# Four-quarter inverse steps and new engine orders in the middle stage of an eight-core attention and RWKV7 block

## The chip, the cores and the metric

The kernel runs on all eight cores of one Trainium2 chip. Each core computes 64 of the 512 tokens and recomputes what these need of the earlier ones, so the cores never exchange data; each reads its weights from HBM itself. The metric is the device time of the slowest core in microseconds. Before the change it is 382.12 us, the median of three runs (380.93 to 382.93).

## The reference

One layer of a hybrid block on x of 512 tokens by 1024 features, with 16 meta tokens in front (528 tokens in all). Everything is float32. What bears on the change:

```
u = rms_norm(h) @ w_in                     # q, k, v of attention; r, k, v, xw, xa, xg of RWKV7; two gates
o_sb = stick_breaking_attention(q, k, v)   # z = qk/8; weights = exp(log_sigmoid(z) - sums of softplus(z) of later keys)
o_rw = rwkv7_time_mix(...)                 # S = S*w + sa (kk*a)^T + v k^T;  y = S r   (token by token, 8 heads of 64)
merged = sigmoid(gate_sb) * (o_sb @ w_branch_sb) + sigmoid(gate_rw) * (o_rw @ w_branch_rw)
h = h + rms_norm(merged @ w_out)
h = h + rms_norm((silu(f @ w_ffn_gate) * (f @ w_ffn_up)) @ w_ffn_down)     # f = rms_norm(h), 2816 wide
```

## The kernel before

Every engine runs its own list of steps; semaphores join them. There are three stages.

**Projections**, up to about 121 us. 17 units of 128 columns of the input weight (`ORDER`, `N_IN` = 17) are loaded by `load_unit` into four `raw` buffers, split by ScalarE and VectorE into a high and a low part (two buffers each) and multiplied with the tokens. The last unit is multiplied in the middle stage (steps V0 to V3).

**The middle stage**, from 121 to 291 us, follows orders written out by hand: `ORDER_PE` for TensorE, and one each for ScalarE, VectorE and GpSimd. A token such as `i2.W3` is a kind, a number and a step:

- `s0` to `s8` (seq): the recurrence in nine chunks of 64 tokens. F makes the products inside a chunk, T0 to T2 turn its operands, Z (with Z1) applies the state, SA the inverse, S renews the state. Chunk c needs the state of chunk c - 1.
- `i0` to `i4` (inv): the inverse of a triangular 64 by 64 matrix per head, for two chunks at a time (i4 for one). A makes the matrix; then five levels follow, each W (TensorE), w (ScalarE copies it), Y (TensorE), x (VectorE writes the masked part) and t (VectorE turns it, in blocks of 32 by 32). s0.SA and s1.SA need i0.x5, and so on.
- `o0` to `o7` RQ and `o0.XG`: this core's own r, q and gate input; `a0`: the attention from the scores Q01, Q23 over the sums C3 to C0 and CM to the product O; `g0` to `g15` G: the two gates; `b0` to `b3` SB: the branch of the attention; `v2`, `v3`: the last values; `p0`: the end of the time mix.

A matmul of `heads` works on 64 rows and 64 columns, a quarter of the array, on pair p and head hd. `one(bnk, c0, n, moved, p, term, ...)` picks the quarter: the rows it reads are those of head hd, turned over for pairs 2 and 3 where the term's first number is 1, and the rows that it writes are turned over for pairs 2 and 3 where `moved` is 1. Where just one of the two is 1, four matmuls in a row stand in four quarters; where both are 0 they stand in two. The steps of the sequence have one of them at 1, the inverse none. A matmul in float32 is two records in the trace.

**The tail**, from 291 us: the other branch, the output projection and the feed-forward layer, 82 units of weights.

The stream of a core's own weights joins the last two stages: `N_OWN` = 111 loads of 512 KB (16 of them 384 KB), issued by SP in one order by `load_own` (L470 to L494), each into a buffer of `ring` once the buffer's last user is done (`own_used`). Load number n is RQ0 to RQ7, XG, G0 to G15 (9 to 24), SB (25 to 28), RW, OUT, FFN and DOWN in this order. The ring starts with one buffer of its own, loaded once u is 4, and 14 that are free when the projections end (SP waits for `w_used` of all 17 units at L510). `more` adds buffers: the halves of four chunk tensors once s3.Z has read chunk 3, nine of the attention's after O, and the other halves after s7.Z:

Of the kernel before, what the change touches and what calls it, by code (L numbers as in the profile page):

```python
# [116 lines left out]
i0.A s0.F i0.W1 s0.T0 v2.VT i0.Y1 s0.T1 v3.V0 i0.W2 s0.T2 v3.V1 i0.Y2 s1.F s0.Z1 s0.Z v3.V2 i0.W3 s1.T0 s1.T1 v3.V3  # L117
i0.Y3 s1.T2 i0.W4 v3.VT s2.F i0.Y4 o0.RQ i0.W5 o1.RQ i0.Y5 o2.RQ i1.A s0.SA o3.RQ s0.S i1.W1 o4.RQ i1.Y1 s1.Z1 s1.Z
o5.RQ i1.W2 s1.SA s2.T0 o6.RQ i1.Y2 s2.T1 s1.S o7.RQ i1.W3 s2.T2 o0.XG i1.Y3 s3.F s2.Z1 s2.Z i1.W4 s3.T0 o0.TR s3.T1
i1.Y4 o0.TQ s3.T2 i1.W5 a0.QM i1.Y5 a0.Q01 i2.A s2.SA a0.Q23 s2.S i2.W1 s3.Z1 s3.Z i2.Y1 s3.SA s4.F i2.W2 s3.S i2.Y2  # L120
s4.T0 s4.T1 i2.W3 s4.T2 i2.Y3 a0.C2 i2.W4 a0.C3 s5.F i2.Y4 s4.Z1 s4.Z i2.W5 a0.C1 i2.Y5 s5.T0 a0.C0 i3.A s5.T1 s4.SA
s5.T2 a0.CM i3.W1 s4.S i3.Y1 s5.Z1 s5.Z i3.W2 s5.SA i3.Y2 a0.O i3.W3 s6.F g0.G i3.Y3 s6.T0 s5.S g1.G i3.W4 s6.T1
s6.T2 g2.G i3.Y4 s7.F s6.Z1 s6.Z g3.G i3.W5 s7.T0 s7.T1 g4.G i3.Y5 s7.T2 g5.G i4.A s6.SA s8.F s8.RK g6.G i4.W1 s6.S
i4.Y1 g7.G s7.Z1 s7.Z i4.W2 s8.RB g8.G i4.Y2 s7.SA s8.T2 i4.W3 g9.G i4.Y3 s7.S i4.W4 g10.G p0.BONUS p0.UP i4.Y4
g11.G s8.Z1 s8.Z g12.G i4.W5 g13.G i4.Y5 g14.G g15.G s8.SA b0.SB s8.OUT1 s8.OUT b1.SB p0.VAR b2.SB p0.SPREAD b3.SB
# [13 lines left out]
s3.v o0.x a0.mmin i1.x5 i2.aab i2.t0 s2.decay i2.x0 s2.s a0.min i2.x1 s3.decay i2.t1 s4.aak s3.s i2.x2 i2.t2 a0.max
a0.mmax a0.u1 i2.x3 s4.v i2.t3 a0.s2 a0.u0 a0.um a0.s3 s5.aak i2.x4 i2.t4 a0.s1 i2.x5 a0.s0 i3.aab i3.t0 s4.decay  # L140
i3.x0 a0.sm s5.v s4.s i3.x1 i3.t1 s5.decay i3.x2 i3.t2 s6.aak i3.x3 i3.t3 s5.s s6.v i3.x4 i3.t4 s7.aak i3.x5 s7.v
i4.aab i4.t0 s6.decay i4.x0 s6.s i4.x1 i4.t1 s8.aak s8.arb s8.ark i4.x2 s7.decay i4.t2 s8.v i4.x3 i4.t3 s7.s p0.bonus
i4.x4 i4.t4 p0.shift p0.gain i4.x5 p0.gated p0.recip p0.norm p0.out
# [1437 lines left out]
```

## Time and profile before

| what | us |
|---|---|
| median of the runs | 382.12 |
| the profiled execution | 381.7 |
| its span on the slowest core | 379.9 |
| spans of the eight cores | 372.5 to 379.9 |
| TensorE busy | 341.1 (90%) |
| TensorE weight loads busy | 247.6 (65%) |
| VectorE busy | 175.9 (46%) |
| ScalarE busy | 128.8 (34%) |
| GpSimd busy | 58.3 (15%) |

The span runs from the first to the last instruction of the slowest core; the time also holds what lies around it. Busy time is a union, so pipelined matmuls are not counted twice. The chain of work that ended last puts 51% of the span on TensorE, 20% of it in the units of own weights (L1178) and 19% in the quarter matmuls (L1203), and 7% on DMA.

### The profile page before, as it was taken

Reading aid. Unit: us, or ns where it says so; the run is one execution under the profiler, and the core shown is the slowest. Engines: PE = TensorE matmul, PEld = TensorE weight load, DVE = VectorE, ACT = ScalarE, POOL = GpSimd, SP = SyncE. Lnnn points to the kernel's source line nnn. Section 1 sums busy time; section 2 is a strip of 40 time slices with the busy share of each in tenths; the row PEclk is TensorE's granted clock in tenths of the full one; section 3 lists DMA queues with packets and bytes.
Section 4 is the critical chain, followed back from the end, with each engine's and each line's share of the span. In section 5 each row is a group of like instructions: output and inputs, shape, how many; then the busy total and the mean of one; then the engine's idle time right before and its main releaser. Section 6 shows DMA issues by size and latency. Waiting matters only on the chain.

```text
span 379.9 us, 10080 instructions; the slowest of 8 cores (372.5 to 379.9 us)
## 1 busy us (share of the span) xinstructions
PE 341.1 (90%) x4546; PEld 247.6 (65%) x4546; DVE 175.9 (46%) x263; ACT 128.8 (34%) x204; POOL 58.3 (15%) x74
## 2 busy tenths in 40 slices
PE   6899999999997897796997999788899999999872
PEld 6799999999997796364886668555554453334210
DVE  1988687979777223232275946224433130111001
ACT  4933283838475123011247242113224021101020
POOL 0040425161636311100112100110000000000000
PEclk9899999999999699899899999999999999999999
DMA  7994313131000006999506000698999999999991
GB/s 171 297 308 140 106 58 110 58 112 55 2 0 3 2 3 182 311 347 333 218 3 215 11 4 3 207 322 334 281 315 293 324 341 299 305 314 325 333 368 49
DMA packets 30587, 70.88 MB, mean 187 GB/s; under 512 B 3536, under 2 KB 14928, under 8 KB 30544
## 3 DMA queue, kind: packets, MB, share of 16 engines
q1 hardware_dynamic: 30544, 70.24, 57.5%
q8 instruction: 36, 0.59, 0.6%
q14 instruction: 7, 0.06, 0.1%
HBM read 69.96 MB, written 0.26 MB: 185 GB/s over the span
## 4 chain that ended last, share of the span: by engine, by line
PE 51%; DMA 7%; issue 4%; DVE 2%; ACT 1%; SPq 0%; DVEq 0%
PE psum L1178 20%; PE psum L1203 19%; DMA b_t<-in_w_down 5%; DMA own_w_projections<-in_w_own 2%; PE psum L1107 2%; PE psum L1326 2%; PE psum L1392 1%; PE psum L1381 1%; PE psum L1185 1%; ACT w_inv L704 1%; PE psum L1329 1%; PE psum L1238 1%; PE psum L1337 1%; PE psum L1395 1%; PE psum L1418 1%
## 5 line engine op out<-in xcount | busy, mean ns | idle before, releaser
L1107 PE MATMUL psum<-h_hi,w_hi 128*128 128x264 f32 x272 | 59.1, 299 | 4.7 <-DVE h_lo L837 4.4
L1107 PE MATMUL psum<-h_lo,w_hi 128*128 128x264 f32 x272 | 56.4, 289 | 0.0
L1107 PE MATMUL psum<-h_hi,w_lo 128*128 128x264 f32 x272 | 56.1, 288 | 0.0
L1107 PEld LDWEIGHTS psum<-h_hi,w_hi 128*128 128x128 f32 x272 | 43.5, 193 | 8.3 <-DVE w_lo L824 3.6
L1107 PEld LDWEIGHTS psum<-h_lo,w_hi 128*128 128x128 f32 x272 | 43.3, 193 | 0.0
L1107 PEld LDWEIGHTS psum<-h_hi,w_lo 128*128 128x128 f32 x272 | 43.1, 192 | 0.0
L704 ACT ACTIVATE w_inv<-psum 128x512 f32<-128x512 f32 (+1 forms) x25 | 13.9, 555 | 55.4 <-PE psum L1203 55.4
L1203 PE MATMUL psum<-x_inv,aab 64*64 64x64 f32 x704 | 26.2, 221 | 6.2 <-issue 2.4
L824 DVE TENSOR_TENSOR w_lo<-w_raw,w_hi 128x1024 fp32r<-128x1024 f32 x17 | 23.2, 1364 | 17.7 <-ACT w_hi L626 17.6
L1203 PEld LDWEIGHTS psum<-x_inv,aab 64*64 64x64 f32 x704 | 22.8, 134 | 13.1 <-DVE x_inv L929 3.4
L932 DVE COPY_PREDICATED x_inv<-byte_masks,psum 128x512 f32<-128x512 uint8 (+1 forms) x20 | 13.5, 674 | 37.1 <-PE psum L1203 37.1
L626 ACT ACTIVATE w_hi<-w_raw 128x1024 fp32r<-128x1024 f32 x17 | 17.9, 1055 | 32.3 <-PE psum L1107 26.9
L1203 PE MATMUL psum<-w_inv,xt 64*64 64x64 f32 x576 | 23.3, 231 | 4.8 <-issue 3.4
L1203 PEld LDWEIGHTS psum<-w_inv,xt 64*64 64x64 f32 x576 | 20.4, 144 | 10.7 <-issue 5.0
L1178 PE MATMUL psum<-own_w_projections,f_t 128*64 128x512 f32 (+1 forms) x96 | 19.6, 550 | 0.0
L812 ACT ACTIVATE act_t<-psum 128x512 f32<-128x512 f32 (+1 forms) x3 | 1.7, 561 | 46.4 <-PE psum L1185 46.4
L1178 PE MATMUL psum<-own_w_projections,h_own 128*64 128x512 f32 x56 | 15.1, 618 | 0.0
L935 DVE STREAM_TRANSPOSE xt<-x_inv 128x512 f32<-128x512 f32 x20 | 14.2, 708 | 0.5
L1178 PEld LDWEIGHTS psum<-own_w_projections,f_t 128*64 128x64 f32 x96 | 6.7, 137 | 11.2 <-issue 11.0
L882 DVE RECIPROCAL rnorm<-ksq 128x528 f32<-128x528 f32 x4 | 13.8, 3453 | 0.1
L610 POOL TENSOR_TENSOR b_t<-b_t,p_chunk 128x256 f32<-128x256 f32 x8 | 5.0, 627 | 51.1 <-PE psum L1203 50.8
L1091 DVE TENSOR_TENSOR z_tok<-psum,gain_last 128x512 f32<-128x512 f32 x1 | 0.7, 691 | 25.5 <-ACT squares L791 25.5
(300 smaller groups left out, 577.8 us busy)
## 6 DMA issues: line engine op xcount, KB each, us to landing
own_w_projections<-in_w_own SPq DMA_DIRECT2D x40, 512.0 KB, 12.0
own_w_attention<-in_w_own SPq DMA_DIRECT2D x18, 512.0 KB, 8.6
w_raw<-in_w_a SPq DMA_DIRECT2D x17, 512.0 KB, 3.9
own_w_attention<-in_w_down SPq DMA_DIRECT2D x9, 512.0 KB, 11.8
own_w_projections<-in_w_ffn SPq DMA_DIRECT2D x10, 384.0 KB, 9.3
own_w_projections<-in_w_down SPq DMA_DIRECT2D x7, 512.0 KB, 18.1
x_feat<-in_xt_in SPq DMA_DIRECT2D x8, 264.0 KB, 8.0
own_w_start<-in_w_own SPq DMA_DIRECT2D x3, 512.0 KB, 9.4
```

The costliest lines, as they stand in the source:

```text
L610: g.tensor_tensor(t, t, pcb, ALU.mult).then_inc(mix_pool, 1)
L626: s_.activation(w_hi[u % SPL][:], raw[u % RAW][:], ACT.Copy).then_inc(w_hi_done, 1)
L704: s_.activation(ww[:, :, 0:m, :], sides(IB, 0, m), ACT.Copy).then_inc(mix_act, 1)
L824: v_.tensor_sub(w_lo[u % SPL][:], raw[u % RAW][:], w_hi[u % SPL][:].bitcast(F32)).then_inc(w_split, 1)
L882: v_.reciprocal(rnorm[:], ksq[:]).then_inc(prep_dve, 1)
L932: v_.copy_predicated((x_t if j == LAST else xx)[:, :, 0:m, :], mask, sides(IB, 256, m)).then_inc(mix_dve, 1)
L935: v_.transpose(blocks(x_t), blocks(xx)).then_inc(mix_dve, 1)
L1107: mm = t_.matmul(o, w[:, k * P:(k + 1) * P], xs[:, k, c0:c1], start=(k == 0 and i == 0), stop=(k == KT - 1 and i == 2))
L1178: mm = t_.matmul(psum[64 * h:64 * h + 64, b, 0:w].rearrange("p (a n) -> p a n", a=2), lhs, in_slot(n)[:, h], start=first, stop=last)
L1185: mm = t_.transpose(psum[:, b, i * P:(i + 1) * P], src[:, i * P:(i + 1) * P], ident)
L1203: mm = t_.matmul(psum[rows(p, hd, moved), bnk + p // 2, o0:o0 + n], w(k, p), m(k, p), start=first, stop=last, skip_group_check=True)
L1326: t_.matmul(psum[64 * i:64 * i + 64, 4, :], h_own[:, n, 1 - i:OWN + 1 - i], w[:, 0:512], start=(n == 0), stop=(n == KT - 1))
```

## The change

Matmuls of A and Y (but for the last level) write turned over for pairs 2 and 3, those of W read turned over, so that each step uses four quarters. The matrices of the second side then lie turned over in `aab` and `x_inv`, and a turn t becomes three instructions: one for the first side and one for each head of the second, which moves it across the lanes. The old t0, which writes the first level's mask, is now called m0; a real t0 follows x0. There are four buffers `xt` in the place of two, the new ones over `v_late` and `norm_scale`. All orders of the middle stage are new: among others O stands behind i2.Y2, all RQ and XG ahead of i1.W1, and the gates among the levels from i2.W3 on. Own weights no longer have a buffer of their own from the start; the first six go into the raw buffers when their last unit is split, and into the two split buffers of unit 15 when that is used. The chunk buffers come at load 25, two buffers of `kT` after Q23 and seven others after O at load 31, the last halves at load 50. On VectorE and ScalarE the gate's gain, UP and the second sigmoid move; the last set of the square root on ScalarE goes. New lists are shown in full for TensorE; those of before stand in the code above.

```diff
-LAST_FROM = 45
+CHUNKS_AT, SCORES_AT, LAST_FROM = 25, 31, 50
...
+i0.A s0.F v2.VT i0.W1 v3.V0 i0.Y1 v3.V1 i0.W2 v3.V2 v3.V3 i0.Y2 s0.T0 s0.T1 s0.T2 i0.W3 v3.VT i0.Y3 s1.F s0.Z1 s0.Z
+i0.W4 o0.RQ i0.Y4 o1.RQ i0.W5 o2.RQ i0.Y5 o3.RQ i1.A o4.RQ o5.RQ o6.RQ o7.RQ o0.XG i1.W1 o0.TQ s1.T0 i1.Y1 s1.T1 s1.T2
+o0.TR i1.W2 s0.SA a0.QM i1.Y2 a0.Q01 i1.W3 s0.S s2.F i1.Y3 s1.Z1 s1.Z i1.W4 a0.Q23 i1.Y4 s2.T0 s2.T1 s2.T2 i1.W5 s1.SA
+i1.Y5 s1.S i2.A i2.W1 s3.F s2.Z1 s2.Z i2.Y1 s3.T0 s2.SA s3.T1 s3.T2 a0.C3 a0.C2 a0.C1 a0.C0 i2.W2 a0.CM i2.Y2 s2.S
+s4.F a0.O i2.W3 g0.G i2.Y3 g1.G i2.W4 s3.Z1 s3.Z i2.Y4 s4.T0 s4.T1 s3.SA g2.G s3.S i2.W5 g3.G i2.Y5 s4.T2 g4.G i3.A
+s4.Z1 s4.Z s5.F g5.G s4.SA i3.W1 s5.T0 s4.S s5.T1 s5.T2 i3.Y1 g6.G i3.W2 g7.G i3.Y2 s6.F s5.Z1 s5.Z i3.W3 g8.G i3.Y3
+g9.G i3.W4 s6.T0 s6.T1 s5.SA s6.T2 i3.Y4 s5.S g10.G i3.W5 g11.G i3.Y5 s7.F g12.G i4.A g13.G g14.G s7.T0 s7.T1 i4.W1
+s7.T2 s6.Z1 s6.Z i4.Y1 g15.G i4.W2 s8.F s6.SA s8.RK s8.RB i4.Y2 s6.S i4.W3 i4.Y3 s7.Z1 s7.Z i4.W4 s7.SA s8.T2 i4.Y4
+s7.S p0.UP i4.W5 s8.Z1 s8.Z i4.Y5 p0.BONUS s8.SA b0.SB s8.OUT1 s8.OUT b1.SB p0.VAR b2.SB p0.SPREAD b3.SB
...
+v2.vo v2.vk i0.w1 i0.w2 v3.vo s0.bh s0.kh i0.w3 v3.vk s0.z i0.w4 i0.w5 o0.uqx i1.w1 o0.xT o0.ur o0.q s1.bh o0.rT i1.w2
+a0.zm s1.kh s0.sa o0.sg a0.z0 i1.w3 a0.mexp a0.z1 i1.w4 a0.mln a0.z3 a0.z2 s2.kh s1.z i1.w5 s1.sa s2.bh a0.exp a0.ln
+i2.w1 s2.z s2.sa s3.bh s3.kh i2.w2 a0.w a0.wm a0.o i2.w3 i2.w4 s3.z s3.sa i2.w5 s4.kh s4.bh s4.z s4.sa i3.w1 s5.bh
+s5.kh i3.w2 g0.sig s5.z i3.w3 i3.w4 s5.sa s6.kh s6.bh i3.w5 i4.w1 s7.kh s6.z s7.bh g1.sig i4.w2 s6.sa p0.set i4.w3
+s7.z i4.w4 s7.sa i4.w5 s8.z s8.sa p0.square p0.root
...
+i0.m0 i0.aab i0.x0 i0.t0 s0.aak i0.x1 i0.t1 i0.x2 i0.t2 s0.v i0.x3 i0.t3 s1.aak i0.x4 i0.t4 i0.x5 i1.m0 i1.aab i1.x0
+i1.t0 o0.xd o0.x i1.x1 i1.t1 s0.decay o0.rd i1.x2 i1.t2 a0.mmin s1.v o0.r s0.s i1.x3 i1.t3 s2.aak o0.rk a0.mmax i1.x4
+i1.t4 a0.min i1.x5 s1.decay s1.s i2.m0 i2.aab i2.x0 i2.t0 s2.v s3.aak a0.max s2.decay a0.u1 a0.s3 a0.u0 a0.um a0.s2
+i2.x1 i2.t1 a0.s1 a0.s0 s3.v a0.sm i2.x2 i2.t2 s2.s s4.aak i2.x3 i2.t3 i2.x4 i2.t4 s3.decay s3.s i2.x5 s4.v i3.aab
+i3.m0 i3.x0 s5.aak i3.t0 s4.decay s4.s i3.x1 i3.t1 s5.v i3.x2 i3.t2 s6.aak i3.x3 i3.t3 s5.decay i3.x4 i3.t4 s5.s s6.v
+i3.x5 s7.aak i4.m0 i4.aab i4.x0 i4.t0 i4.x1 s7.v i4.t1 s6.decay s8.aak i4.x2 i4.t2 s8.arb s6.s i4.x3 i4.t3 s8.ark
+s7.decay s8.v i4.x4 s7.s i4.t4 p0.gain i4.x5 p0.bonus p0.shift p0.gated p0.recip p0.norm p0.out
...
+i0.ident v2.vs i1.ident s0.kp s0.bp v3.vs i3.ident i2.ident s1.bp s1.kp o0.q2 s2.bp s2.kp o0.rt a0.mask i4.ident s3.kp
+s3.bp s4.kp s4.bp s5.kp s5.bp s6.bp s6.kp s7.bp s7.kp
...
-        xt = [batch(f"xt{i}") for i in range(2)]
+
+        def instead(name, at_):
+            return nc.alloc_sbuf_tensor_at(name, [P, 2, 4, C], F32, offset=at_)
+
+        xt = [batch(f"xt{i}") for i in range(2)] + [instead("xt2", v_late_at), instead("xt3", rs_tok_at)]
...
-        early = slots_in("start", cursor[0], end)
-        early_slots = len(early)
-        ring = early + slots_in("projections", free_a, free_a + 4096 * late_slots)
+        last_in = [max(u for u in range(N_IN) if u % RAW == i) for i in range(RAW)]
+        was_raw = [(f"split{last_in[i]}", free_a + 4096 * i) for i in sorted(range(RAW), key=last_in.__getitem__)]
+        ring = [s for since, at_ in was_raw for s in slots_in(since, at_, at_ + 4096)]
+        for i in sorted(range(SPL), key=lambda i: (i - N_IN) % SPL):
+            for first in (RAW, RAW + SPL):
+                at_ = free_a + 4096 * (first + i)
+                ring += slots_in(f"used{N_IN - SPL + (i - N_IN) % SPL}", at_, at_ + 4096)
+        early_slots = RAW + SPL
+        ring += slots_in(f"used{N_IN - 1}", free_a + 4096 * (RAW + 2 * SPL), free_a + 4096 * late_slots)
 
 
         more = {
-            W_GATE_SB + len(ring): [(f"chunk{C0_4}", t[:, :, 0:4 * C]) for t in (at, bt, kt, vv)],
-            W_GATE_SB + len(ring) + 4: slots_in("attention", att_at, att_end) + slots_in("attention", zs_at, zs_end),
+            CHUNKS_AT: [(f"chunk{C0_4}", t[:, :, 0:4 * C]) for t in (at, bt, kt, vv)],
+            SCORES_AT: slots_in("scores", att_at, vtok_at) + slots_in("attention", vtok_at, att_end) + slots_in("attention", zs_at, zs_end),
             LAST_FROM: [(f"chunk{C1_4}", t[:, :, 4 * C:8 * C]) for t in (at, bt, kt, vv)],
...
-                elif since == "projections":
-                    sp.wait_ge(w_used, N_IN)
+                elif since.startswith("split"):
+                    sp.wait_ge(w_split, int(since[5:]) + 1)
+                elif since.startswith("used"):
+                    sp.wait_ge(w_used, int(since[4:]) + 1)
+                elif since == "scores":
+                    sp.wait_ge(mix_pe, upto(MIX_PE, "att", 0, "Q23"))
...
-                if u >= 4 and n < early_slots:
-                    load_own(n)
-                    n += 1
+            for n in range(early_slots):
+                load_own(n)
+            n = early_slots
...
-                    if n >= 2:
-
-                        for e in BATCHES[n - 2]:
+                    if n >= 4:
+
+                        for e in BATCHES[n - 4]:
                             pool.wait_ge(mix_pe, upto(MIX_PE, "seq", e, "SA"))
-                    g.tensor_copy(xt[n % 2][:].rearrange("p b m n -> p (b m) n"),
+                    elif n == 2:
+                        pool.wait_ge(mix_pe, upto(MIX_PE, "value", PAIRS - 1, "VT"))
+                    g.tensor_copy(xt[n % 4][:].rearrange("p b m n -> p (b m) n"),
...
+            def side_of(t, lanes, b, m):
+                return t[lanes, b, 0:m, :].rearrange("p m n -> p (m n)")
...
-                    elif s == "t0":
+                    elif s == "m0":
...
-                        v_.transpose(blocks(x_t), blocks(xx)).then_inc(mix_dve, 1)
+                        v_.transpose(side_of(x_t, slice(0, P), 0, m), side_of(xx, slice(0, P), 0, m))
+                        for hd in range(2):
+                            ins = v_.transpose(side_of(x_t, head(hd), 1, m), side_of(xx, head(1 - hd), 1, m))
+                        ins.then_inc(mix_dve, 1)
...
-                            mm = heads(IB, 2 * C * e, C, 0, [(0, chunk(bt), chunk(at))])
+                            mm = heads(IB, 2 * C * e, C, 1, [(0, chunk(bt), chunk(at))])
...
-                            mm = heads(IB, 2 * C * e, C, 0, [(0, of_batch(aab, e), of_batch(xx, e))])
+                            mm = heads(IB, 2 * C * e, C, 0, [(1, of_batch(aab, e), of_batch(xx, e))])
...
-                            mm = heads(IB, 256 + 2 * C * e, C, 0, [(0, of_batch(w, e), of_batch(m, e))])
+                            mm = heads(IB, 256 + 2 * C * e, C, int(j != LAST), [(0, of_batch(w, e), of_batch(m, e))])
```

## Rows read from the trace of the kernel before

**Rows 1.** The page: span, and the DMA share in 40 slices.

```profile
span 379.9 us, 10080 instructions; the slowest of 8 cores (372.5 to 379.9 us)
...
DMA  7994313131000006999506000698999999999991
```

**Rows 2.** Stretches: length, busy us of PE, PEld, DVE, ACT, POOL; clock, DMA, GB/s.

```profile
121.00:238.10 117.10, 101.94 (x2329) 80.54 (x2331) 51.01 (x96) 33.88 (x65) 17.03 (x29) 0.94 0.41 133
238.10:291.30 53.20, 46.32 (x962) 27.65 (x962) 18.19 (x44) 13.97 (x30) 2.49 (x4) 1.00 0.91 297
291.30:355.00 63.70, 63.55 (x334) 26.00 (x334) 10.59 (x17) 8.55 (x16) 0.00 (x0) 1.00 1.00 317
355.00:373.00 18.00, 13.57 (x61) 3.48 (x57) 0.00 (x0) 1.98 (x3) 0.00 (x0) 1.00 0.89 312
373.00:379.90 6.90, 1.45 (x6) 0.48 (x6) 1.55 (x3) 0.95 (x3) 0.00 (x0) 0.91 0.17 38
```

**Rows 3.** Waits of SP: queue and line, whom for, us in total, times, longest.

```profile
SPq L510 <- PE psum L1107: 52.4, 1, 52.4
SPq L488 <- PE psum L1418: 34.4, 1, 34.4
```

**Rows 4.** Timeline of SP, 196 to 250 us: start, us, line, DMA, count.

```profile
203.05 0.64 SPq L488 DMA_DIRECT2D v_t<-in_w_own  x1
238.14 5.64 SPq L488 DMA_DIRECT2D own_w_attention<-in_w_own  x9
```

**Rows 5.** The chain that ended last: start us, us, what, records.

```profile
145.22 8.82 DMA own_w_projections<-in_w_own
...
237.48 0.61 PE psum L1418 x16
...
242.20 1.01 PE psum L1178 x4
...
354.99 17.95 DMA b_t<-in_w_down
```

**Rows 6.** Timeline of TensorE, three steps: start, us, line, records.

```profile
190.22 1.15 PE L1203 MATMUL psum<-x_inv,aab 64*64 64x64 f32 x32
...
263.33 0.68 PE L1203 MATMUL psum<-w_inv,xt 64*64 64x64 f32 x16
...
284.56 0.46 PE L1203 MATMUL psum<-z_st,xt 64*64 64x64 f32 x16
```

**Rows 7.** Waits of TensorE from 121 to 238.1 us.

```profile
PE psum L1326 <- DMA own_w_projections<-in_w_own: 3.4, 1, 3.4
PE psum L1203 <- issue: 3.0, 3, 1.5
PE psum L1203 <- DVE x_inv L929: 2.3, 2, 2.2
PE psum L1337 <- issue: 2.2, 1, 2.2
```

**Rows 8.** The page: the queue that carries instructions.

```profile
q8 instruction: 36, 0.59, 0.6%
```

**Rows 9.** Groups by shape, ScalarE and VectorE, 120:292 us: busy, mean ns.

```profile
L704 ACT ACTIVATE w_inv<-psum 128x512 f32<-128x512 f32 x20 | 11.9, 597 | 46.7 <-PE psum L1203 46.7
L716 ACT ACTIVATE z_st<-psum 128x256 f32<-128x256 f32 x9 | 3.4, 383 | 20.7 <-PE psum L1203 20.7
...
L762 ACT ACTIVATE softplus<-softplus 128x2048 f32<-128x2048 f32 x1 | 1.9, 1911 | 0.0
...
L766 ACT ACT_TABLE_LOAD x1 | 1.3, 1283 | 0.0
...
L935 DVE STREAM_TRANSPOSE xt<-x_inv 128x512 f32<-128x512 f32 x20 | 14.2, 708 | 0.5
L932 DVE COPY_PREDICATED x_inv<-byte_masks,psum 128x512 f32<-128x512 uint8 x16 | 11.7, 732 | 33.0 <-PE psum L1203 33.0
...
L922 DVE TENSOR_TENSOR aab<-psum,consts 128x512 f32<-128x512 f32 x4 | 2.8, 692 | 6.1 <-PE psum L1203 6.1
```

More of the change, by code:

```diff
@@ L116 @@
 ORDER_PE = order("""
[L117 to L125, printed above, removed]
+i0.A s0.F v2.VT i0.W1 v3.V0 i0.Y1 v3.V1 i0.W2 v3.V2 v3.V3 i0.Y2 s0.T0 s0.T1 s0.T2 i0.W3 v3.VT i0.Y3 s1.F s0.Z1 s0.Z
@@ L131 @@
-a0.z2 i2.w1 s3.z a0.exp s3.sa i2.w2 a0.ln a0.mln i2.w3 s4.bh s4.kh i2.w4 s4.z i2.w5 a0.w s4.sa s5.bh s5.kh i3.w1
-a0.wm s5.z i3.w2 s5.sa a0.o i3.w3 i3.w4 s6.bh s6.kh s6.z i3.w5 s7.bh s7.kh s6.sa i4.w1 g0.sig i4.w2 s7.z o0.sg s7.sa
-i4.w3 i4.w4 s8.z i4.w5 p0.set s8.sa p0.square p0.root g1.sig p1.set
+v2.vo v2.vk i0.w1 i0.w2 v3.vo s0.bh s0.kh i0.w3 v3.vk s0.z i0.w4 i0.w5 o0.uqx i1.w1 o0.xT o0.ur o0.q s1.bh o0.rT i1.w2
+a0.zm s1.kh s0.sa o0.sg a0.z0 i1.w3 a0.mexp a0.z1 i1.w4 a0.mln a0.z3 a0.z2 s2.kh s1.z i1.w5 s1.sa s2.bh a0.exp a0.ln
@@ L134 @@
+i2.w1 s2.z s2.sa s3.bh s3.kh i2.w2 a0.w a0.wm a0.o i2.w3 i2.w4 s3.z s3.sa i2.w5 s4.kh s4.bh s4.z s4.sa i3.w1 s5.bh
+s5.kh i3.w2 g0.sig s5.z i3.w3 i3.w4 s5.sa s6.kh s6.bh i3.w5 i4.w1 s7.kh s6.z s7.bh g1.sig i4.w2 s6.sa p0.set i4.w3
+s7.z i4.w4 s7.sa i4.w5 s8.z s8.sa p0.square p0.root
 """)
 ORDER_DVE = order("""
-i0.aab i0.t0 s0.aak i0.x0 i0.x1 i0.t1 s0.v i0.x2 s1.aak i0.t2 i0.x3 i0.t3 s1.v s2.aak i0.x4 i0.t4 i0.x5 i1.aab i1.t0
-s0.decay i1.x0 s0.s i1.x1 i1.t1 s1.decay i1.x2 i1.t2 s1.s s2.v i1.x3 s3.aak i1.t3 o0.rd i1.x4 o0.r i1.t4 o0.xd o0.rk
@@ L139 @@
[L139 to L143, printed above, removed]
+i0.m0 i0.aab i0.x0 i0.t0 s0.aak i0.x1 i0.t1 i0.x2 i0.t2 s0.v i0.x3 i0.t3 s1.aak i0.x4 i0.t4 i0.x5 i1.m0 i1.aab i1.x0
@@ L213, in build @@
         sg = sb("sig_xg", [P, OWN])
+        v_late_at = cursor[0]
         v_late = sb("v_late", [P, T])
+        rs_tok_at = cursor[0]
         rs_tok = sb("norm_scale", [P, T])
@@ L235, in build @@
         kT = sb("kT", [P, PAIRS, T])
+        vtok_at = cursor[0]
         vtok = sb("v_tok", [P, QB, 512])
@@ L918, in _ @@
                     mask = sides_of(bytes_[:, j * C:j * C + C], m)
-                    x_t = xt[n % 2]
+                    x_t = xt[n % 4]
                     if s == "aab":
@@ L927, in _ @@
                     elif s == "x0":
-                        dve.wait_ge(mix_dve, last_of(MIX_DVE, "inv", n, ("t0", "aab")))
+                        dve.wait_ge(mix_dve, last_of(MIX_DVE, "inv", n, ("m0", "aab")))
                         v_.transpose(blocks(xx), blocks(x_t)).then_inc(mix_dve, 1)
@@ L1029, in _ @@
                     if s == "gain":
+                        dve.wait_ge(mix_pe, upto(MIX_PE, "post", 0, "UP"))
                         for p in range(PAIRS):
@@ L1303, in _ @@
                         pe.wait_ge(mix_dve, upto(MIX_DVE, "inv", b, f"x{LAST}"))
-                        mm = heads(SB_, C_Z, C, 1, [(0, of_batch(xt[b % 2], e), whole(z_st))])
+                        mm = heads(SB_, C_Z, C, 1, [(0, of_batch(xt[b % 4], e), whole(z_st))])
                     if s == "OUT1":
@@ L1430, in _ @@
                         pe.wait_ge(gup_in, 16)
+                        pe.wait_ge(mix_dve, last_of(MIX_DVE, "seq", LAST_C, ("v", "aak", "ark", "arb")))
                         pe.wait_ge(mix_act, upto(MIX_ACT, "own", 0, "sg"))
```

6 lines of the change are left out of this document (1 added, 5 removed).

## The prediction

> **What bounds the kernel now.** I read the page first [rows 1]; one of its 40 slices is 9.5 us. The DMA line is 0 from slice 11 to 15 (95 to 143 us), 9 in slices 17 to 19 (152 to 181 us), nearly 0 from slice 23 to 25 (209 to 238 us) and 8 or 9 from slice 27 (247 us) to the end. So two stretches wait on something other than bytes, and the last third moves bytes without a pause. The stretches [rows 2] say the same with numbers: from 291.3 to 355 us TensorE is busy 63.55 of 63.7 us and the DMA engines at a share of 1.00; from 355 to 373 us TensorE has 13.57 us of work in 18. The chain of waits [rows 5] names what it waits for there: the last weight, landed 17.95 us after 354.99, at 372.94. The end is therefore the end of the weight stream plus what follows it, 379.9 - 372.9 = 7.0 us. When the stream starts is told by the waits of SP [rows 3]: 52.4 us until the last unit of the projections is used (L510), and 34.4 us until the product O of the attention (L1418). The timeline of SP [rows 4] gives the restart: nothing is issued between 203.7 and 238.14 us, where O ends (237.48 + 0.61, [rows 5]). From there 83 of the 111 weight loads remain (numbers 28 to 110: the attention's buffers come at W_GATE_SB + 15 + 4) and take 372.94 - 238.14 = 134.8 us, 1.62 us each. So what moves the end is the time of O, and the middle stage ahead of it: 117.1 us from 121.0 to 238.1, of which TensorE is busy 101.94 at a granted clock of 0.94 [rows 2].
>
> **The change, part by part.**
>
> *Four quarters.* A step of the inverse whose matmuls stay in two quarters takes 0.68 us for 8 products (16 records) and 1.15 us for 16 [rows 6]: 8 more cost 0.47 us, and 0.21 us is the last one running out. A step of the sequence that uses four quarters takes 0.46 us for 8 [rows 6], so 0.25 us without the run-out. Packing gives back 0.22 us for each 8 products. Ahead of O the new order has 24 full steps of 16 products that are packed (A, W1 to W4 and Y1 to Y4 of i0; A, W1 to W5, Y1 to Y4 of i1; A, W1, Y1, W2, Y2 of i2; Y5 stays in two quarters) and one half step: 24 x 0.44 + 0.22 = 10.8 us.
>
> *The order.* O now stands behind i2.Y2 instead of i3.Y2. Eleven full steps go behind it (i2.W3 to Y5, i3.A to Y2), 11 x 0.94 = 10.3 us, and of the sequence 320 records (s3's SA, S, Z1, Z; s4 but for F; s5 but for S) at 0.25 us for 16, 5.0 us, with 0.5 us for the pauses between Z1 and Z: 15.8 us together. No step comes from behind O to before it.
>
> *Early weights.* The wait for the second RQ weight, 3.4 us on TensorE [rows 7], goes: six weights are asked for while the projections still run, when the DMA line is at 1 or 0 [rows 1], and RQ6, RQ7 and XG are asked for when V3 is used. The chain has 8.82 us from that issue to the landing [rows 5], and five RQ steps plus a batch's end lie ahead of RQ6, so I cost this at nothing; without that cover it is the same 3.4 us again. The early loads queue on SP behind all loads of the projections, so they delay none.
>
> *Added waits.* i2.ident on GpSimd waits for v3.VT; behind it stand s1.bp and s1.kp, which s1.T0 needs only after XG, so nothing. UP waits for s8's aak, ark and arb, and the gain for UP; behind UP stands i4.W5, and the gain is needed only after OUT: nothing, or the 0.4 us of one such VectorE step.
>
> *Small ends.* TensorE is idle 15.2 us ahead of O [rows 2]. Of this 3.4 is the weight, 5.2 is idle time labelled issue [rows 7], and 6.6 are ends on DVE, ScalarE and POOL. I take the 6.6 as gone with the old order and count new ones. i2.A and i2.W1 now stand side by side, so aab 0.69, m0 0.73, x0 0.71 (as a turn) and the run-out 0.21 lie bare: 2.3 us [rows 9]. After i1.Y5 x5 takes 0.73 and only S covers it: 0.5. The first W1 waits 2.2 us today [rows 7]; VT in front of it leaves 1.3. Six places in i0 to i2 have less filler than the 0.60 us of ScalarE's copy or the 0.73 us of DVE's [rows 9]: 6 x 0.4 = 2.4. On ScalarE exp and ln (1.91 us each [rows 9]) stand in front of i2.w1 and table loads of 1.28 us between the copies: six loads ahead of O (sg, mexp, mln, exp, ln, w) where there are two today; most fall where ScalarE waits anyway; I take 3.5 us as seen by TensorE (none if all fall in idle time; 4 x 1.28 + 1.91 = 7.0 if none does). O waits for exp of the scores with its table load: 1.5. Sum 11.5 us.
>
> *Clock.* At 0.94 over 117.1 us, 7.0 us are lost to the lower level [rows 2]. With the load wait gone I take half of it as gone: 3.5 us (bounds 0 and 7).
>
> *Transposes.* A turn of 128x512 takes 708 ns [rows 9]; now it is three, of 128, 64 and 64 lanes, on half the columns, and there is a t0 more in each batch. No row shows a half turn. ScalarE's copy of 128x256 takes 0.38 where one of 128x512 takes 0.60 [rows 9]; by that each of the three is 0.4, 1.2 us; bounds 0.75 and 2.1. Between x and the next Y lie W 0.47 + 0.21 and the copy 0.60 = 1.28 us, which hide 1.2. At 2.1 each, about five levels ahead of O are bare by 0.8 us: 4 us more.
>
> **The sum.** 117.1 - 10.8 - 15.8 - 3.4 - 6.6 - 3.5 + 11.5 = 88.5 us, so O ends at 209.5. Loads 23 and 24 then wait for the first two gate products, and the stream is whole from s3.Z on, when the chunk buffers come free (W3, Y3, W4 at 0.5 each, two gate products of 1.01 [rows 5], Z1 and Z 1.0: 4.5 us): 214.0. From there 86 loads remain, three more than today since the ring has a buffer less and the attention's come later in the list: 134.8 + 3 x 1.65 = 139.8 us, last landing 353.8. With 7.0 behind it the span is 360.8, and with 381.7 - 379.9 = 1.8 us around it **362.6 us**, beside 381.7 for the profiled execution and 382.12 for the median of before. TensorE alone would not be the end: O to the last SB product is 53.2 today [rows 2]; plus 15.8 that came over, less 8.8 of packing (15 full and 10 half steps), 60.2, so 269.7; then 63.7 + 13.6 + 6.9 of [rows 2], 353.9 of span, 7 us below the stream. Gains behind O are thus hidden; those before it count in full.
>
> The idle time labelled issue [rows 7] I read as instruction fetches held up beside the weights: a queue of instructions moved 36 packets in the span [rows 8]. I keep its 5.2 us, since more of the middle stage now runs beside loads. The Trainium skill, Runtime: NRT & Kernel Launch, Instruction fetch mechanics, has the fetch of the next 16 KiB mostly hidden behind issue; by that rule the term would be 0 and the time 357. The idle time of [rows 7] speaks against it here.
>
> Of the table loads the rows show 1283 ns each and one in front of ln right after exp. The Trainium skill, ScalarE: Activation LUTs, What ACT_TABLE_LOAD costs, adds a drain of about 1.38 us to every switch; an estimate by that page, with three of the six loads on the path, is 4.1 us more, 367. No row here shows the drain.
>
> **Rivals.**
> 1. *Packing buys nothing on the path.* Each level is matmul, copy, matmul, select, and copy (0.60) and select (0.73) stay as they are, so the shorter matmul uncovers them or the three turns. For it: both stand in every level [rows 9]. Against: TensorE is busy 101.9 of 117.1, so filler is there. O then ends 10.8 us later and TensorE's own end comes 19.6 later (353.9 + 19.6 + 1.8): 375.
> 2. *Stalls go with the order.* The fetch is hidden (5.2) and half of the new ends (5.7) too: 362.6 - 10.9 = 352. TensorE's own end moves with it, to 345.
> 3. *The stream restarts no earlier.* SP issues in order: load 23 waits for the first gate product, so behind O, where today loads 24 to 27 are out by 203.7 us [rows 4] ahead of O. If the chain of the attention (six table loads, exp and ln in front of i2.w1, w) holds O at 238.1, 86 loads start at 242.6: 382.4 + 7.0 + 1.8 = 391. It decides from an O that ends after 229. For it: from the scores to O a chain runs over POOL, DVE and ScalarE, and exp, ln and w alone are 3 x (1.91 + 1.28) = 9.6 us of it [rows 9]. Against: Q23, where it starts, comes earlier in the work of TensorE, behind i1.W4 and no longer behind i2.A.
> 4. *It does nothing*: O at 229, three loads more eat the rest: 382.
>
> **Chances.** The forecast 0.52 (its own range 355 to 369), rival 1 0.18, rival 2 0.15, rival 3 0.07, rival 4 0.04, and 0.04 for a time below 348. The range 348 to 376 leaves out some 0.15. About 0.5% is what a measurement of this kernel tells from no change; faster by more 0.89, within 0.04, slower 0.07.
>
> **What would show it.** Right: the inverse's full steps at 0.69 us; no wait for a weight in L1326; O's end near 209; SP's longest wait on L1418 shorter, and no pause of DMA from 215 us; the last landing 7 us before the end with a DMA share near 1 from there on. Wrong: steps that still take 1.15 us; idle time ahead of L704's copies; ACT_TABLE_LOAD in front of w_inv; a last weight that TensorE does not wait for.

## The result and the profile after

The changed kernel takes **378.15 us** (375.77 to 378.47), the kernel before 382.52 us beside it: a ratio of 0.987, 95% interval [0.982, 0.992]. A later measurement gave 378.87 us and 0.991 [0.987, 0.994]. A median is of all runs; a ratio leaves out those in a slower state that some executions of any version fall into. So the change is faster by some 4 us, about 1%, where 19.5 were forecast; 362.6 is far off and 378.15 lies above the upper end of the range (376).

The page of the profiled execution (378.07 us; its slowest core is core 4), the span and the two lines of DMA in 40 slices:

```profile
span 376.3 us, 10134 instructions; the slowest of 8 cores (365.0 to 376.3 us)
...
DMA  6983313122232269970000399977186999999991
GB/s 163 313 276 113 111 58 107 63 68 88 71 111 78 93 161 324 322 262 3 3 2 2 83 275 322 375 241 224 35 310 185 327 325 313 288 310 341 322 417 49
```

A slice is 9.4 us. The stream does restart earlier than in [rows 1], from slice 23 (207 us). But it doesn't run through: at slice 29 (263 to 273 us) it is down to 35 GB/s. The forecast had no pause after 215 us.

Stretches of the same core: us, then busy us of PE, PEld, DVE, ACT and POOL, granted clock, DMA share, GB/s. The cuts are the end of O, the end of the SB products, a point just ahead of the last wait, and the last landing:

```profile
121.00:210.40 89.40, 74.94 (x1660) 55.52 (x1663) 51.40 (x106) 34.20 (x57) 17.85 (x28) 0.89 0.39 126
210.40:288.20 77.80, 60.58 (x1636) 38.23 (x1638) 37.13 (x90) 18.74 (x42) 3.72 (x6) 0.91 0.73 234
288.20:352.00 63.80, 63.65 (x332) 26.04 (x334) 10.48 (x17) 7.34 (x14) 0.00 (x0) 1.00 1.00 318
352.00:369.40 17.40, 14.51 (x59) 3.90 (x55) 0.00 (x0) 1.98 (x3) 0.00 (x0) 0.90 0.88 338
```

Beside [rows 2]: O ends at 210.4, not 238.1, so 27.7 us earlier, as forecast (209.5). But the stretch from O to the last SB product takes 77.8 us, where 53.2 stood before and 60.2 were forecast. From there on next to nothing has changed. The gain was made ahead of O and given back right behind it.

TensorE's waits in these two stretches: line, whom for, us in total, times, longest.

```profile
PE psum L1229 <- issue: 5.3, 5, 1.8
PE psum L1229 <- DVE x_inv L951: 2.2, 1, 2.2
...
PE psum L1229 <- issue: 15.6, 9, 3.9
PE psum L1229 <- DVE xt L959: 0.6, 1, 0.6
```

TensorE's lines are shifted by 26 against [rows 7]. The weight wait ahead of RQ is gone. Behind O there is one wait that counts, and it is not one for another engine: 15.6 us in nine pieces, up to 3.9 us each, labelled issue, which means that the profile shows nothing that TensorE waited for.

The chain that ended last, its long pieces behind O (start us, us, what):

```profile
223.85 2.91 issue
...
230.43 3.27 issue
...
236.92 3.93 issue
...
274.98 1.94 issue
...
280.67 1.90 PE psum L1204 x4
...
352.80 16.54 DMA own_w_used<-in_w_down
```

280.67 is the first SB product, which I call b0 from here on. The last line is the last weight, as in [rows 5]. SP's timeline shows why b0 matters (start, us, line, DMA, count):

```profile
249.87 10.13 SPq L505 DMA_DIRECT2D own_w_used<-in_w_own  x5
270.18 0.55 SPq L505 DMA_DIRECT2D a_t<-in_w_own  x1
270.77 0.63 SPq L505 DMA_DIRECT2D b_t<-in_w_own  x1
...
272.80 1.14 SPq L505 DMA_DIRECT2D own_w_used<-in_w_own  x2
282.62 0.55 SPq L505 DMA_DIRECT2D a_t<-in_w_own  x1
```

Nothing is issued from 260.0 to 270.18 (load 50 waits for the buffers of the second chunk group, free at s7.Z) and from 273.9 to 282.62 (load 56 waits for the buffer that the first SB product reads). So the ring is full, and the 55 loads that remain wait for b0.

One core is not the kernel, so the table has means over the eight cores of the profiled execution of each run: end of O, start of b0, last landing and span, in us; idle time labelled issue ahead of O and from O to the last SB product; time lost to the lower clock in the same two stretches; and the ratio to the kernel before. E1 to E10 are the experiments.

| run | O | b0 | landing | span | issue | clock loss | ratio |
|---|---|---|---|---|---|---|---|
| before | 233.6 | 279.9 | 368.8 | 375.9 | 5.1 + 5.1 | 3.6 + 1.3 | 1 |
| changed | 205.9 | 273.1 | 364.6 | 371.7 | 5.4 + 12.1 | 6.8 + 5.8 | 0.987 |
| E1 no stream behind O | 205.9 | 257.3 | 390.4 | 397.4 | 5.8 + 2.4 | 6.4 + 0.6 | one run |
| E2 three in flight | 206.9 | 272.6 | 364.5 | 371.6 | 5.4 + 11.1 | 7.9 + 5.5 | 0.984 |
| E3 unpacked | 206.2 | 274.3 | 367.6 | 374.6 | 1.6 + 8.1 | 1.3 + 2.8 | 0.994 |
| E4 packed, old orders | 235.4 | 281.5 | 371.8 | 379.1 | 7.8 + 7.6 | 11.8 + 2.9 | 1.001 |
| E5 no early weights | 211.9 | 279.2 | 371.7 | 378.8 | 7.4 + 13.0 | 8.9 + 5.1 | 1.003 |
| E6 early weights alone | 228.4 | 275.6 | 365.2 | 372.3 | 3.0 + 5.2 | 2.5 + 2.1 | 0.986 |
| E7 b0 held back | 205.1 | 278.3 | 368.1 | 375.1 | 5.5 + 12.1 | 6.0 + 6.2 | 0.995 |
| E8 two loads shifted | 205.9 | 276.2 | 366.2 | 373.2 | 5.8 + 13.4 | 6.6 + 9.1 | 0.990 |
| E9 five loads early | 207.6 | 272.3 | 362.1 | 369.1 | 6.9 + 10.5 | 7.9 + 5.5 | 0.987 |
| E10 one more buffer | 207.3 | 273.6 | 362.3 | 369.2 | 6.6 + 11.6 | 7.9 + 6.0 | 0.979 |

The first two rows hold the puzzle: O is 27.7 us earlier, b0 6.8 us, the landing 4.2 us.

### The profile page after: what moved, and what is told of

Same layout as the page of the kernel before. It is cut to its first block and busy times, and to the rows that moved or that the text cites. A ratio compares the mean times of both kernels' runs of the same rounds, so it can differ in the third digit from the quotient of the medians.

```text
span 376.3 us, 10134 instructions; the slowest of 8 cores (365.0 to 376.3 us)
## 1 busy us (share of the span) xinstructions
PE 330.0 (88%) x4546; PEld 234.6 (62%) x4546; DVE 195.0 (52%) x318; ACT 131.6 (35%) x205; POOL 60.2 (16%) x74
## 5 line engine op out<-in xcount | busy, mean ns | idle before, releaser
L1229 PE MATMUL psum<-x_inv,aab 64*64 64x64 f32 x704 | 19.5, 235 | 11.1 <-issue 8.4
L1229 PEld LDWEIGHTS psum<-x_inv,aab 64*64 64x64 f32 x704 | 15.1, 143 | 18.7 <-issue 10.0
L959 DVE STREAM_TRANSPOSE xt<-x_inv 64x256 f32<-64x256 f32 (+1 forms) x50 | 20.7, 413 | 0.7
L1229 PEld LDWEIGHTS psum<-w_inv,xt 64*64 64x64 f32 x576 | 11.4, 143 | 5.5 <-ACT w_inv L723 2.7
L1229 PE MATMUL psum<-w_inv,xt 64*64 64x64 f32 x576 | 14.1, 234 | 0.7 <-DVE xt L959 0.6
L1204 PE MATMUL psum<-own_w_used,f_t 128*64 128x512 f32 (+1 forms) x68 | 14.2, 550 | 0.0
L1229 PE MATMUL psum<-s_st,a_t 64*64 64x64 f32 x144 | 11.2, 260 | 2.8 <-issue 1.9
L629 POOL TENSOR_TENSOR b_t<-b_t,p_chunk 128x256 f32<-128x256 f32 x8 | 6.9, 862 | 37.5 <-PE psum L1229 37.2
L1204 PE MATMUL psum<-own_w_used,h_own 128*64 128x512 f32 x48 | 12.7, 615 | 0.0
```

Of the source, the lines that this page charges most:

```text
L629: g.tensor_tensor(t, t, pcb, ALU.mult).then_inc(mix_pool, 1)
L959: ins = v_.transpose(side_of(x_t, head(hd), 1, m), side_of(xx, head(1 - hd), 1, m))
L1204: mm = t_.matmul(psum[64 * h:64 * h + 64, b, 0:w].rearrange("p (a n) -> p a n", a=2), lhs, in_slot(n)[:, h], start=first, stop=last)
L1229: mm = t_.matmul(psum[rows(p, hd, moved), bnk + p // 2, o0:o0 + n], w(k, p), m(k, p), start=first, stop=last, skip_group_check=True)
```

## The experiments

### E1 and E2: is it the weights that run beside TensorE?

The forecast let the stream run through the stretch behind O. E1 keeps it out: load 25 waits for s7.Z, so hardly a weight is moved in that stretch. E2 lets it run with at most three loads in flight.

```
                 if n == 25:                                    # E1
+                    sp.wait_ge(mix_pe, upto(MIX_PE, "seq", 7, "Z"))
+                if 23 <= n <= 55:                              # E2
+                    sp.wait_ge(*own_landed(n - 3))
```

E1:


> The changed kernel with load 25 held until s7.Z, so that from some 220 us to s7.Z no weight is in flight; the stream starts late and the whole gets slower (400 us or more), which is not the question. Theory: the long idle times labelled issue between g4 and s7.Z (2.9, 3.3 and 3.9 us) go, less than 3 us of issue in all between O and s7.Z where it is 13.7 now, and O to s7.Z takes 45 to 50 us where it is 59.8. Rival (fetching itself is too slow for packed steps): at least 9 us of issue stay there, and O to s7.Z stays above 55 us.

E2:


> The changed kernel, but for loads 23 to 55 SP waits until the load three before has landed, so that at most three weights are in flight while the middle stage runs behind O; the tail is left alone. Theory (fetches of TensorE's instructions stand behind the weights in flight, and the deeper the queue, the longer they take): idle time labelled issue behind O falls from 15.6 us to 8 or less, O to the last SB product from 77.8 us to 66 to 70, and the time from 378 to 366 to 372. Rival (the packed steps use up their instructions faster than any fetch brings them, whatever is in flight): 15.6 us stays within 2 us and the time stays at 376 to 381.

The slowest core of E1, its stretch from O (208.1) to the last SB product (268.9):

```profile
208.10:268.90 60.80, 55.84 (x1636) 35.53 (x1638) 37.96 (x91) 18.63 (x42) 3.73 (x6) 0.98 0.27 75
```

The first waits of TensorE in it:

```profile
PE psum L1231 <- issue: 1.7, 2, 1.4
PE psum L1206 <- DMA k_t<-in_w_own: 0.8, 1, 0.8
```

And the page's DMA parts for 208 to 254 us, in 40 slices of 1.15 us:

```profile
GB/s 0 0 110 328 61 342 68 18 14 0 0 7 14 0 0 14 0 0 0 14 0 0 14 0 0 14 0 0 0 14 7 0 0 14 0 0 0 14 0 0
```

The same 1636 matmuls as in the changed kernel take 60.8 us instead of 77.8, close to the forecast's 60.2, with 2.2 us of issue (1.7 and 0.5 at another line) and a clock of 0.98. The lone 7s and 14s are instruction fetches (14 GB/s over 1.15 us is 16 KB, and two instruction queues have nine and two packets in 215 to 254 us): they go on at their pace, and without weights beside them they hold TensorE up by next to nothing. So the dense steps alone are not the cause; the weights beside them are. E2 took 376.04 us, ratio 0.984 [0.978, 0.989], with 11.1 us of issue behind O: a short queue doesn't help. On its slowest core it moves 232 GB/s in that stretch, where the changed kernel moves 234. So how many loads are open beyond three is not what counts; that the stream is there is. That a fetch stands behind the three that stay open, some 4.9 us of transfer at 1.62 us each, this run can't exclude. The time of E1, 402.89 us, says only what it costs to hold the stream back.

In the changed kernel these stretches hold two of the stalls (core 4: columns as above):

```profile
230.40:233.70 3.30, 0.03 (x5) 0.01 (x2) 1.03 (x3) 0.57 (x1) 0.00 (x0) 1.00 0.97 315
233.70:236.90 3.20, 3.20 (x127) 2.20 (x126) 1.76 (x4) 0.66 (x2) 0.00 (x0) 1.00 1.05 348
236.90:240.90 4.00, 0.07 (x5) 0.05 (x4) 1.15 (x3) 0.00 (x0) 0.00 (x0) 0.75 0.99 351
240.90:245.00 4.10, 4.10 (x73) 2.37 (x75) 0.41 (x1) 2.48 (x3) 0.00 (x0) 0.50 1.03 421
```

and the DMA queues in the third of them:

```profile
q1 hardware_dynamic: 380, 1.39, 96.8%
q8 instruction: 1, 0.02, 1.8%
```

TensorE stands for 3.3 us, works for 3.2, stands for 4.0, and then works at a granted clock of 0.50, the lower of its two levels (1.2 of 2.4 GHz). All the while the DMA engines are full. One packet of instructions falls into the stall from 236.9, and one each into those from 223.9 and 230.4. So the stall from 236.9 is paid twice, once as idle time and once at the lower clock behind it. Not every one is: behind the one from 230.4 the clock stayed at 1.00. On the eight cores 23 of the 38 issue stalls of over 1 us behind O are followed by a mean clock below 0.8 in the next 2.5 us.

That these stalls end with a fetch shows on all cores: 33 of the 38 hold a packet of queue q8, and in each of the 33 TensorE goes on 1.0 to 1.6 us after the packet's end. In E1 nearly as many such packets fall between O and the last SB product (96, where the changed kernel has 98), and 6 stalls of over 1 us are left.

### E3 and E4: what is packing worth?

E3 is the changed kernel with the inverse's matmuls back in two quarters and the old whole turn; E4 is the kernel before with packing, its half-column turns and nothing else.

```
-                            mm = heads(IB, 2 * C * e, C, 0, [(1, of_batch(aab, e), of_batch(xx, e))])
+                            mm = heads(IB, 2 * C * e, C, 0, [(0, of_batch(aab, e), of_batch(xx, e))])
...                                              # E3; the same for A and Y. E4: the other way round
```

E3:


> The changed kernel with the inverse back in two quarters and the turn back to one instruction; orders, buffers and early loads stay. By its work it is 19.6 us longer on TensorE (10.8 ahead of O, 8.8 behind). If packing gains what the rows say ahead of O, O ends 8 to 12 us later, at 218 to 222. Theory of the fetch: behind O most of the 8.8 us comes back as less idle time labelled issue (15.6 falls to 10 or less), so that the time rises by 5 to 10 us to 383 to 388. If issue stays at 15.6, O to the last SB product grows to 86 and the time rises by 15 or more.

E4:


> The kernel before with the four-quarter steps alone (with the three-part turn and the new t0): orders, buffers and loads of before. If packing shortens TensorE's path in the old orders, 12 us come off ahead of O (26 full steps) and the time falls by 8 to 12 us. If, as in the new orders, it is given back by dependent work, fetches and clock, O's end stays within 4 us of 238 and the time within 1% of before.

Stretches ahead of and behind O, first of E3's slowest core:

```profile
121.00:206.90 85.90, 78.21 (x1657) 61.58 (x1658) 41.92 (x79) 33.30 (x55) 17.34 (x27) 0.98 0.41 131
206.90:282.10 75.20, 66.67 (x1638) 45.66 (x1638) 31.03 (x66) 18.96 (x42) 3.72 (x6) 0.95 0.72 229
```

and of E4's slowest core:

```profile
121.00:238.10 117.10, 92.16 (x2331) 69.64 (x2333) 64.94 (x136) 33.76 (x65) 17.04 (x29) 0.89 0.42 133
238.10:291.10 53.00, 44.62 (x965) 24.80 (x964) 21.92 (x59) 14.02 (x30) 2.48 (x4) 0.95 0.91 283
```

E4 is the plainest: against the first two of [rows 2], TensorE is busy 9.8 us less ahead of O, and O ends at the same 238.1. The clock went from 0.94 to 0.89 and issue takes 10.0 us there. E4's ratio is 1.001 [0.999, 1.004]: packing in the old orders buys nothing. In the new orders it buys little at most: E3's ratio is 0.994 [0.989, 0.998] beside 0.987 and 0.991 of the changed kernel, with overlapping intervals, and O is at 206.2 without packing and 205.9 with it. By the table packing adds 7.8 us of issue and 8.5 us of clock loss over both stretches (17.5 + 12.6 less 9.7 + 4.1), 16.3 us; b0 comes out 1.2 us earlier. TensorE's busy time less the clock loss is 138.9 us in E3 and 119.3 in the changed kernel, over both stretches in the mean. By this estimate the matmuls save 19.6 us, just what the rows promised (10.8 and 8.8). Stalls and clock take 16.3 of it; waits for VectorE, ScalarE and GpSimd, 6.4 us in E3 and 9.6 with packing, take another 3.2.

### E5 and E6: what are the early weights worth?

E5 is the changed kernel with all own weights asked for behind the projections, as before; E6 is the kernel before with the early ring and early loads alone (old orders, old steps); it keeps the 32 buffers of before, one of them free from the start, and so has seven early loads where the changed kernel has six and 31 buffers.

```
-            for n in range(early_slots):            # E5
-                load_own(n)
-            n = early_slots
             sp.wait_ge(w_used, N_IN)
+            n = 0
-                if u >= 4 and n < early_slots:      # E6
-                    load_own(n)
-                    n += 1
+            for n in range(early_slots):
+                load_own(n)
+            n = early_slots
```

E5:


> The changed kernel with its first six own weights asked for only when V3 is used, as all others were before. If the early loads carry part of O's earlier end, RQ waits again for 4 to 9 us, O ends at 211 to 216 where it ends at 202 to 210 now, and the time rises by 4 to 8 us. If the orders carry it alone, O stays within 3 us and the time within 2 us.

E6:


> Kernel before (two-quarter inverse steps, old orders, old turns) with one edit of the change alone: the ring begins with a buffer that is free from the start and with the raw and split buffers as they come free, and seven own weights are asked for before the middle stage. Theory: the weight wait ahead of RQ (3.4 us) goes, O ends 3 to 6 us earlier, and since the first SB product hangs on the chain behind O, the time falls by 3 to 6 us (ratio .984 to .992). Rival: the early weights pay only together with the new orders, since in the old orders the weights wait lies beside other waits: within 1.5 us (ratio .996 to 1.004).

E5 took 384.88 us, ratio 1.003 [1.000, 1.006]. E6 took 377.22 us, ratio 0.986 [0.983, 0.989], as fast as the whole change. In E6's slowest core TensorE waits for no weight any more ahead of O; the one of [rows 7] is gone and these are the first that are left:

```profile
PE psum L1212 <- DVE x_inv L938: 2.3, 2, 2.2
PE psum L1212 <- issue: 1.4, 3, 0.7
PE psum L1346 <- issue: 1.4, 1, 1.4
```

and the stretch up to O:

```profile
121.00:229.20 108.20, 98.79 (x2331) 78.64 (x2333) 51.10 (x96) 33.89 (x67) 17.19 (x29) 0.97 0.38 124
```

So the early weights carry the whole net gain, and the new orders with packing, in a ring of one buffer fewer, carry none: E5, which has them without the early weights, is where before was. What they would be worth with the 32nd buffer no run shows by itself; E10 below has it and is at 0.979 and 0.983, with intervals that overlap E6's. E6 gains 5.2 us at O, more than the 3.4 us of the weight wait on the slowest core. In the mean over the cores TensorE's waits for weights ahead of O are 1.9 us in the kernel before and gone in E6; by the table 2.1 us more are less issue and 1.1 us less clock loss. That fewer loads then run beside TensorE ahead of O would explain these two; it is argued, not tested.

### E7: does the end hang on b0?

```
+                    if n == 0:
+                        for _ in range(24):
+                            keep_clock(1, 0)
                     own_unit(W_SB + n, 0, oT[:, n, :], n == 0, n == PAIRS - 1)
```

> Changed kernel, with 24 extra 128x128 products on TensorE (about 5 us of it) placed right before the first SB product; nothing else is touched, and the transfers that are already in flight go on. Theory: by then all buffers of the ring are full, so the transfers stand still until the SB products hand buffers back, and the end follows that first product: last landing and time move by the same 5 us (4 to 6), the time to 382 to 384. Rival: the stream has slack, or is bound by the whole amount of bytes from an earlier point: the time grows by no more than 2 us.

The slowest core of E7, the added work, and b0 behind it:

```profile
276.01 5.62 PE L1264 MATMUL psum<-consts,ones 128*128 128x128 f32 x48
281.57 1.08 PE L1204 MATMUL psum<-a_t,o_sb 128*64 128x512 f32 x4
```

SP around it:

```profile
273.66 1.31 SPq L505 DMA_DIRECT2D own_w_used<-in_w_own  x2
282.69 0.55 SPq L505 DMA_DIRECT2D a_t<-in_w_own  x1
```

The added work took 5.62 us. b0 came 5.2 us later in the mean, the landing 3.5 us, the span 3.4 us; 381.41 us and 0.995 [0.992, 0.998], by the ratios 1.6 us more than the changed kernel in the same measurement (0.991) and 2.9 more than in the first (0.987). That lies between the two expectations: of the delay about two thirds reach the last landing of the profiled execution, and a third to a half the measured time. The rest has its place: in the changed kernel 51 or 52 of the 56 loads issued have mostly landed when b0 starts (54 on the slowest core), in E7 mostly 54, and the loads that follow b0 share the DMA engines with those still in flight. From b0 to the last landing it is 91.4 us there and 89.8 here. So b0 sets the end, but not alone.

### E8 to E10: can the ring take up the slack?

E8 moves the place where the second chunk group's buffers enter the ring by two loads (LAST_FROM 52 for 50). E9 hands b, k and v of the chunks over right after their transposes, which puts five loads into the idle time ahead of O. E10 does so with different places and has one buffer more, 32 as before.

```
-CHUNKS_AT, SCORES_AT, LAST_FROM = 25, 31, 50
+CHUNKS_AT, SCORES_AT, LAST_FROM = 24, 29, 51        # E10; E9: 23, 28, 50
+        ring = slots_in("start", cursor[0], end) + ring
+        early_slots = RAW + SPL + 1
-            CHUNKS_AT: [(f"chunk{C0_4}", t[:, :, 0:4 * C]) for t in (at, bt, kt, vv)],
+            CHUNKS_AT: slots_in("scores", att_at, vtok_at) + [(f"turn{C0_4}", t[:, :, 0:4 * C]) for t in (bt, kt, vv)],
...
```

E8:


> The changed kernel with the last chunk buffers at load 52, not 50: loads 50 and 51 go into the two ring buffers that G14 and G15 leave, instead of waiting for s7.Z. If the stream's pause from 260 to 270 us is what costs, two more loads (3.2 us) land ahead of it and the time falls by 2 to 3.5 us. If the end is set by TensorE's lateness alone, it falls by less than 1 us.

E9:


> The changed kernel with buffers given out at their real last use: the two of kT after Q23 at load 23, three chunk tensors after s3.T2 (and later s7.T2), the fourth after Z, so that five loads move into the empty stretch from 178 to 212 us. Theory (31 buffers are full when the first SB product frees one, and the end is that product plus the 55 loads that are left, some 87 us): the time falls only by what TensorE gains behind O, 0 to 4 us, and the distance from the first SB product to the last landing stays 85 to 89 us. Rival (the end is the number of loads left behind O): five loads of 1.6 us less, 368 to 371.

E10, first and second run:


> As the kernel with early buffers, with one buffer more in the ring (the place where before had the one for the first load). Theory of the full ring: one load more is ahead of the first SB product, so the distance from there to the last landing falls by 1.5 us, and the time by 1 to 2 us against the same kernel without it. Rival (the count behind O): the same time as without it, within 0.7 us.

> The changed kernel with one more ring buffer (chunk buffers b, k and v handed over after the turn instead of the chunk products, loads 24, 29 and 51 in place of 25, 31 and 50), in five rounds. Theory: with one buffer more, one load less is left when the first SB product starts, some 1.6 us; the time is 1 to 3 us below that of the changed kernel in the same call (ratio .976 to .984). Rival: the gain seen in three rounds was scatter: within .003 of the changed kernel's ratio.

E8: 378.56 us, 0.990 [0.986, 0.994], no gain; s7.Z came 3.2 us later in the mean, with more clock loss. E9: 378.72 us, 0.987 [0.979, 0.994], which does not tell it from the changed kernel; its four runs go from 373.52 to 400.43 us, and the profiled one, with a landing 2.5 us earlier, is the quickest of them, so whether it gains stays open. E10: 375.36 us, 0.979 [0.974, 0.984]; in the second measurement 377.11 us and 0.983 [0.978, 0.988], beside 378.87 us and 0.991 of the changed kernel. From b0 to the landing it has 88.6 us, about the 88.9 of before, not 91.4. E10 is ahead of the changed kernel by 2 to 3 us both times; the intervals overlap a little, and from E2 (0.984) and E6 (0.986) it is not told apart.

## Why the prediction was wrong, point by point

**What bounds the kernel**: half right. The last landing plus 7.0 to 7.3 us was the end in every run, in the mean over the cores. That O sets when it comes did not survive the change: E3, E5 and E6 have O at 206.2, 211.9 and 228.4 and landings at 367.6, 371.7 and 365.2, the latest O with the earliest landing. The stream is bound a second time, by b0. The kernel before already stood at that limit: its load 57 is issued at 286.07 us, right behind its first SB product (284.95 + 1.08). There O and b0 bound the stream together, so moving O alone could give little: O came 27.7 us earlier, b0 6.8.

**The step that failed** is the cover "gains behind O are hidden", with TensorE alone 7 us below the stream, and in it the term of 60.2 us from O to the last SB product. It measured 77.8 on the slowest core. It reached the sum through the stream's 139.8 us: the 86 loads started at 215.27 us, near the forecast's 214.0, and took 154.1 (to 352.80 + 16.54). Of the 17.6 us that the term was short, 9.2 are issue (15.6, where the trace of before has 6.4 in the 53.2 us that I started from) and 7.0 are clock (0.09 of 77.8, where those 53.2 us had none); 1.4 us are left. I had seen the idle time labelled issue, had read it as fetches held up beside the weights, and then kept it at 5.2 us ahead of O and added nothing behind it, where my own order put 15.8 us more of small matmuls beside a full stream. E1 shows the term without that stream: 60.8. That it meets 60.2 so closely is in part luck, as the 60.2 still held the 6.4 us of issue and E1 has 2.2; but the count of the work was right to within 1 or 2 us, and its company was what I left out.

**The stream** "whole from s3.Z on": 86 loads at 1.62 us need b0 by about 354 - 91 = 263 us, since a ring of 31 buffers holds no more. b0 came at 273.1 in the mean and 280.6 on the slowest core. The forecast never stated that condition. Of its signs the step of 0.69 us, the weight wait that is gone and O's end near 209 came true; "no pause of DMA from 215 us" is the one that failed.

**Four quarters**: the steps take 0.69 us as forecast, and [rows 6] had them at 1.15:

```profile
124.78 0.69 PE L1229 MATMUL psum<-x_inv,aab 64*64 64x64 f32 x32
```

But the 10.8 us ahead of O did not reach O: with and without packing it ends at 206 (E3). That O's end was met (210.4 for 209.5) is luck, by misses that cancel: on the slowest core the clock lost 9.8 us (0.11 of 89.4) where I had 3.5, the ends came to 9.2 us (14.5 us of idle time less 5.3) where I had 11.5, and TensorE's work without the clock loss was 65.1 us, where 94.9 less 10.8 and 15.8 make 68.3.

**Clock**: I took half of 7.0 us back. It went the other way: in the mean 3.6 us became 6.8 ahead of O and 1.3 became 5.8 behind it. Packing brought more of it (E3 has 1.3 and 2.8), as it brought more stalls; behind many of the stalls TensorE ran at the lower level, but not behind all.

**Early weights**: the 3.4 us term was too small; they are worth 6.0 us at O and 6 to 7 us of time in the new orders (E5 against the changed kernel), 5.2 and 5.9 in the old ones (E6 against the kernel before), the whole net gain. The term priced the wait alone and not the issue and clock loss that went with it.

**Turns**: 0.44 us for the 128-lane part and for each 64-lane part; the 0.4 held, and so did its cover but for one wait of 0.6 us behind O (L959). The last weight did end 7 us before the span, and TensorE did wait for it.

**Table loads**: six stand ahead of O, as forecast, and no drain shows beside them: one runs from 170.03 to 171.31 us, with ScalarE's work ending at 170.01 ahead of it and going on at 171.32. The estimate of 367 with a drain finds no support.

**The rivals**: rival 1, packing buys nothing on the path, is nearest in time (375; rival 4 has 382) and right about packing. Its reason is a smaller part of it: TensorE's waits for VectorE, ScalarE and GpSimd ahead of O did grow with packing, by 2.4 us in the new orders (E3 beside the changed kernel) and 5.3 us in the old ones (E4 beside the kernel before); the stalls and the clock took most of the gain. Nor did O come 10.8 us late, as it had it. Rival 2, the stalls go with the order, is the reverse of what happened. The Trainium skill, Runtime: NRT & Kernel Launch, Instruction fetch mechanics, has the next fetch mostly hidden behind issue. By the runs that holds where no weights move (E1: 2.4 us from O to the last SB product in the mean) and fails beside a full stream (12.1 us).

## What to carry to other kernels

Before costing a step that moves dense small matmuls to another place, look at what the DMA engines do there: a fetch that costs next to nothing in a quiet stretch stood in stalls of up to 3.9 us beside a weight stream here, and time lost to the lower clock came on top (12.6 us beside 17.5 of issue in the changed kernel, 4.1 beside 9.7 in E3, 14.7 beside 15.4 in E4). Where a ring of buffers feeds the end, write down the time by which its first consumer must start, and check that consumer's own chain against it. And when a change has several parts, run each alone: here the early loads carried the whole net gain.
